# Half-sequence stages with two buffer slots for the RG-LRU gates and decays

## The chip, the cores and the metric

The kernel runs as one program on the 8 cores of one Trainium2 chip. Cores 0 to 3 each take one latent sequence of 1024 tokens, cores 4 to 7 each take four context sequences of 256 tokens; all run the same instructions on different data. The metric is the device time of the slowest core in microseconds (us). Engines are named as in the profile: PE is TensorE (matmul), ACT is ScalarE, DVE is VectorE, POOL is GpSimd, SP is SyncE.

## The reference

Two layers of a hybrid backbone are computed. Each has an attention branch, a recurrent branch (RG-LRU) and a convolution branch, which are merged, and then a feed-forward part. The change touches the recurrent branch alone, which for each direction d is:

```python
xb = _dwconv(xb, lp['lru_conv_w'], lp['lru_conv_b'], LRU_CONV // 2)      # width 4
...
r = jax.nn.sigmoid(jnp.einsum('btnc,ncd->btnd', xblk, lp['lru_wa'][d]) + lp['lru_ba'][d])
i = jax.nn.sigmoid(jnp.einsum('btnc,ncd->btnd', xblk, lp['lru_wx'][d]) + lp['lru_bx'][d])
log_a = -LRU_C * jax.nn.softplus(-lp['lru_lambda'][d]) * r
a = jnp.exp(log_a)
b = jnp.sqrt(-jnp.expm1(2.0 * log_a)) * (i * xf)
h = _linear_scan(a, b, h0[:, d], reverse=(d == 1))       # h_t = a_t * h_(t-1) + b_t
```

The two directions are summed; the final states are an output.

## The kernel before

Activations are kept with channels on the 128 partitions and the 1024 tokens along the free dimension. The 512 recurrent channels are four chunks of 128 (`c` = 0 to 3), and a chunk's tokens are four segments of 256 (`NSEG`, `SEG`) or two halves of 512 (`th`), the size of a PSUM bank.

`Prog.add` records every operation with the keys that it reads and writes, and `Prog.emit` writes each engine's operations in the order in which the program recorded them, with a wait on a semaphore wherever an operation needs another one's end. Nothing reorders: the order of the code is the order on each engine, and an engine that waits holds up all that is behind it. PSUM banks are handed out in turn, seven of them (`next_bank`); a matmul group waits until the bank's last readers are done. Helpers record most operations, so the profile shows them under a helper's line: L367 for ACT, L370 for DVE's two-operand operations, L374 for DVE's and POOL's operations with a scalar, L392 for matmul groups. L833 is the scan.

The stage that the change touches lies between attention and merge, once in each layer (lines 773 to 844). For each chunk:

- PE convolves the chunk (8 matmuls), and ACT writes the result twice (Identity): `xl` in float32, `xlb` in bfloat16 for the gate matmuls.
- For each direction `d`: PE makes the four gate matmuls (two gates, two halves). ACT takes four Sigmoids of 128x512 into `Rb` and `Ib`. DVE scales `Rb` by the channel's decay constant (L806). ACT takes Exp of it into `Ab`, Exp of twice it into `Sb`, and Sqrt(1 - Sb) in place, each 128x1024. DVE multiplies `Ib` by `xl` (L811) and `Sb` by `Ib` (L812), then runs four scans of 256 with a 128x1 operation between them (the state carried over, times a flag that is 0 on context cores), and copies the final states to `fin`.
- DVE adds the two directions' states, `H0` and `H1`, into `lruT` (L842). `H1` is the same memory as `Rb`, so the next chunk's first Sigmoid waits for this addition.
- PE runs the conformer convolution of the same chunk number (`conf_conv`, 62 matmuls with diagonal matrices that POOL has built), and ACT writes its two halves to `cvo`.

When all four chunks are done, the layer norm of `cvo` and the merge follow.

Sigmoid, Exp and Sqrt do not lie in one table of ACT: the trace has an ACT_TABLE_LOAD instruction wherever the kind changes. Identity is taken in whatever table is there.

Of the kernel before, what the change touches and what calls it, by code (L numbers as in the profile page):

```python
# [176 lines left out]
def build_program(stop_after=None, taps=()):  # L177
    nc = bass.Bass("TRN2", target_bir_lowering=False)
    es = ExitStack()
    P = Prog()  # L180
# [167 lines left out]
    def PB(b):  # L348
        return psum[:, b, :]
# [11 lines left out]
    def act(out, in_, func, r, w, bias=None, scale=None):  # L361
        kw = {}
        if bias is not None:
            kw["bias"] = bias
        if scale is not None:
            kw["scale"] = scale
        return P.add("act", lambda e: e.activation(out=out, in_=in_, func=func, **kw), r=r, w=w)  # L367

    def dve_tt(out, in0, in1, op, r, w, eng="dve"):
        return P.add(eng, lambda e: e.tensor_tensor(out=out, in0=in0, in1=in1, op=op), r=r, w=w)  # L370

    def dve_ts(out, in0, s1, op0, r, w, s2=None, op1=None, eng="dve"):
# [75 lines left out]
    for l in range(DEPTH):  # L448
# [290 lines left out]
        o = 0  # L739
        xl = AF32(o, [128, T]); o += 4096  # L740
        xlb = ABF(o, [128, T]); o += 2048
        Rb = AF32(o, [128, T]); o += 4096
        Ab = AF32(o, [128, T]); o += 4096
        Sb = AF32(o, [128, T]); o += 4096
        Ib = AF32(o, [128, T]); o += 4096
        H0 = AF32(o, [128, T]); o += 4096
        H1 = Rb
        lru_end = o
        cdg = ABF(o, [128, 2, 31, 128]); o += 2 * 31 * 256
        cvo = AF32(o, [128, 4, T]); o += 16384  # L750
# [2 lines left out]
        def cdg_build(c, fence=()):  # L753
            for k in range(31):
                dve_ts(cdg[:, c % 2, k, :], identb[:], V(l, "cw", k * 4 + c, 1), ALU.mult, ["identb", "vecs"],
                       (list(fence) if k == 0 else []) + [akey(("cdg", c % 2, k))], eng="pool")
# [13 lines left out]

        cdg_build(0, att_fence)
        cdg_build(1)
        for c in range(4):
            xv = xbpad[:, c, :].rearrange("p (s t) -> p s t", s=NSEG)
            cb = []
            for th in range(2):
                b = next_bank()
                cb.append(b)
                mm_group(b, [(lrudg[:, k * 4 + c, :], xv[:, 2 * th:2 * th + 2, k:k + SEG]) for k in range(4)],
                         r=[("xbpad", c, 0), ("xbpad", c, 1), ("xbpad_h", c, 0), ("xbpad_h", c, 1)] +  # L780
                           [("lrudg", k * 4 + c) for k in range(4)])
            for th in range(2):
                tsl = slice(th * 512, (th + 1) * 512)
                act(xl[:, tsl], PB(cb[th]), AF.Identity, [pskey(cb[th]), "vecs"],
                    (att_fence if (c == 0 and th == 0) else []) + [akey(("xl", th))], bias=V(l, "lcb", c, 1))
                act(xlb[:, tsl], PB(cb[th]), AF.Identity, [pskey(cb[th]), "vecs"], [akey(("xlb", th))],
                    bias=V(l, "lcb", c, 1))
            for d in range(2):
                Hd = H0 if d == 0 else H1
                hk = "H%d" % d  # L790
                gb = {}
                for gt in range(2):
                    for th in range(2):
                        b = next_bank()
                        gb[(gt, th)] = b
                        mm_group(b, [(lruw[:, (d * 2 + gt) * 4 + c, :], xlb[:, th * 512:(th + 1) * 512])],
                                 r=["lruw", ("xlb", th)])
                RK = [akey(("R", 0)), akey(("R", 1))]
                for th in range(2):
                    tsl = slice(th * 512, (th + 1) * 512)  # L800
                    act(Rb[:, tsl], PB(gb[(0, th)]), AF.Sigmoid, [pskey(gb[(0, th)]), "vecs"],
                        [("R", th)] + ([("H1", s_) for s_ in range(NSEG)] if th == 0 else []),
                        bias=V(l, "lba", d * 4 + c, 1))
                    act(Ib[:, tsl], PB(gb[(1, th)]), AF.Sigmoid, [pskey(gb[(1, th)]), "vecs"], [akey(("I", th))],
                        bias=V(l, "lbx", d * 4 + c, 1))
                dve_ts(Rb, Rb, der[:, 32 + d * 4 + c:33 + d * 4 + c], ALU.mult, RK + [("der", 4)], RK)  # L806
                act(Ab, Rb, AF.Exp, RK, [akey("A")])
                act(Sb, Rb, AF.Exp, RK, [akey("S")], scale=2.0)
                act(Sb, Sb, AF.Sqrt, ["S"], ["S"], bias=1.0, scale=-1.0)
                IK = [("I", 0), ("I", 1)]  # L810
                dve_tt(Ib, Ib, xl, ALU.mult, IK + [("xl", 0), ("xl", 1)], IK)  # L811
                dve_tt(Sb, Sb, Ib, ALU.mult, ["S"] + IK, ["S"])  # L812
                order = range(NSEG) if d == 0 else range(NSEG - 1, -1, -1)
                prev = None
                for s_ in order:
                    seg = slice(s_ * SEG, (s_ + 1) * SEG)
                    if prev is None:
                        init = h0t[:, l * 8 + d * 4 + c:l * 8 + d * 4 + c + 1]
                        ik = ["h0t"]
                    else:  # L820
                        col = (prev + 1) * SEG - 1 if d == 0 else prev * SEG
                        init = initb[:, s_:s_ + 1] if d == 0 else initb[:, 4 + s_:5 + s_]
                        dve_ts(init, Hd[:, col:col + 1], flag[:, 0:1], ALU.mult, [akey((hk, prev)), "flag"],
                               [("initb", d, s_)])
                        ik = [("initb", d, s_)]
                    if d == 0:
                        o_, a_, b_ = Hd[:, seg], Ab[:, seg], Sb[:, seg]
                    else:
                        lo, hi = s_ * SEG, (s_ + 1) * SEG
                        o_ = Hd[:, lo:hi][:, ::-1]  # L830
                        a_ = Ab[:, lo:hi][:, ::-1]
                        b_ = Sb[:, lo:hi][:, ::-1]
                    P.add("dve", lambda e, o_=o_, a_=a_, b_=b_, init=init: e.tensor_tensor_scan(  # L833
                        out=o_, data0=a_, data1=b_, initial=init, op0=ALU.mult, op1=ALU.add),
                        r=["A", "S"] + ik, w=[akey((hk, s_))] + (RK if d == 1 else []))
                    prev = s_
                hv = Hd.rearrange("p (s t) -> p s t", s=NSEG)
                colsel = SEG - 1 if d == 0 else 0
                fv = fin[:, :].rearrange("p (s x) -> p s x", s=NSEG)[:, :, d * 4 + c:d * 4 + c + 1]
                P.add("dve", lambda e, fv=fv, hv=hv, colsel=colsel: e.tensor_copy(out=fv, in_=hv[:, :, colsel:colsel + 1]),  # L840
                      r=[(hk, s_) for s_ in range(NSEG)], w=[("fin", d, c)])
            dve_tt(lruT[:, c, :], H0, H1, ALU.add, [("H0", s_) for s_ in range(4)] + [("H1", s_) for s_ in range(4)],  # L842
                   [("lruT", c)])
            conf_conv(c)
        fb = next_bank()
# [513 lines left out]
```

How the kernel before makes its waits and increments, by code:

```python
        def run(e, name):  # L128
            known = {}
            for op in per_eng[name]:
                waits = {}
                for d in op.deps:
                    p = ops[d]
                    if p.chan is not None:
                        key = ("c", p.chan)
                        val = 16 * p.cord
                    else:
                        if p.eng == "pe" and name == "pe":
                            continue
                        key = ("e", p.eng)
                        val = p.sigcount
                    if known.get(key, 0) >= val:
                        continue
                    if waits.get(key, 0) < val:
                        waits[key] = val
                for key, val in waits.items():
                    sem = csem[key[1]] if key[0] == "c" else esem[key[1]]
                    e.wait_ge(sem, val)
                    known[key] = val
                ins = op.fn(e)
                if op.chan is not None:
                    ins.then_inc(csem[op.chan], 16)
                elif op.sig:
                    ins.then_inc(esem[name], 1)
```

## Time and profile before

| | us |
|---|---|
| timed runs of the kernel before, median of 2 | 2092.24 (2080.55 and 2103.93) |
| the profiled execution, its own time | 1922.13 |
| its span, slowest core (core 5) | 1920.6 |
| spans of the 8 cores | 1912.1 to 1920.6 |
| RG-LRU stage of the first layer, first `xl` write to the end of the last `lruT` addition | 311.27 to 434.80 |
| the same of the second layer | 1226.31 to 1348.80 |

| busy over the span | us | share |
|---|---|---|
| PE | 1547.4 | 81% |
| ACT | 782.1 | 41% |
| DVE | 769.8 | 40% |
| POOL | 435.7 | 23% |

A row of the timeline gives the start of an instruction in us from the span's start, the time from its start to its end (or to the end of the last of several, "x4"), engine, line, operation, output and inputs by the program's names, and the shape. In brackets stands how long the engine had been idle before it and what ended the wait. `sb_arena` is the memory in which `xl`, `Rb`, `Ab`, `Sb`, `Ib`, `H0` and `cvo` lie; `ps` is PSUM. Rows of groups end in busy time, mean ns of one, and the idle time before them with what ended it. Shares of busy time are means over stages with different limits, so they don't say what a stage is worth.

### The profile page before, as it was taken

What the parts mean: (1) busy time and instruction counts of PE and PEld (TensorE: products, weight loads), DVE (VectorE), ACT (ScalarE), POOL (GpSimd) and SP (SyncE); (2) the same over time, 40 slices, a digit from 0 to 9 for tenths busy, and PEclk for the clock granted to TensorE, in tenths of its full rate; (3) what the DMA queues carried; (4) which work ended last, traced back from release to release, by engine and by line L of the source; (5) the groups of instructions that cost most, each with busy time, mean ns of one, the idle gap of its engine ahead of it and who ended that gap; (6) DMA issues with size and microseconds to landing.
All of it is one profiled execution on the core that took longest, in us unless ns stands there. A gap on an engine that the chain in (4) does not pass through costs nothing.

```text
span 1920.6 us, 23477 instructions; the slowest of 8 cores (1912.1 to 1920.6 us)
## 1 busy us (share of the span) xinstructions
PE 1547.4 (81%) x7602; PEld 675.2 (35%) x7602; DVE 769.8 (40%) x1082; ACT 782.1 (41%) x1112; POOL 435.7 (23%) x763
## 2 busy tenths in 40 slices
PE   2299997666998299999909999766699929999992
PEld 1144332222443144444404433222244304444442
DVE  0061565554444422221255256545544442222125
ACT  1303666774222543431150366677422254334114
POOL 1400015701321132321330001470132113332100
PEclk7599998887999699999959999878799959999996
DMA  9945541002876144437914564100187613434612
GB/s 172 143 67 89 84 54 10 8 2 20 80 79 81 22 56 56 58 40 83 140 22 70 84 97 47 18 6 3 15 81 78 86 22 47 64 49 42 61 15 88
DMA packets 222486, 112.27 MB, mean 58 GB/s; under 512 B 128096, under 2 KB 219680, under 8 KB 222368
## 3 DMA queue, kind: packets, MB, share of 16 engines
q0 software_dynamic: 211792, 98.64, 42.0%
q1 hardware_dynamic: 10576, 12.13, 2.0%
q8 instruction: 65, 1.06, 0.2%
q14 instruction: 53, 0.43, 0.1%
HBM read 203.06 MB, written 6.32 MB: 109 GB/s over the span
## 4 chain that ended last, share of the span: by engine, by line
PE 72%; DVE 9%; ACT 8%; issue 4%; DMA 4%; POOL 2%; DVEq 0%; ACTq 0%; POOLq 0%; SPq 0%
PE ps L392 63%; ACT sb_arena L367 4%; PE ps L711 4%; DVE sb_xT L370 3%; PE ps L712 2%; DMA sb_wsl<-w_mod 2%; DVE sb_arena L370 2%; ACT sb_hT L367 2%; DVE sb_arena L833 2%; ACT L367 1%; POOL sb_arena L374 1%; PE ps L879 1%; PE ps L461 1%; DMA sb_maskb<-maskb 1%; PE ps L880 1%
## 5 line engine op out<-in xcount | busy, mean ns | idle before, releaser
L392 PE MATMUL ps<-sb_hT,sb_wsl 128*128 128x512 bf16 x2976 | 666.0, 383 | 77.0 <-ACT sb_hT L367 77.0
L392 PEld LDWEIGHTS ps<-sb_hT,sb_wsl 128*128 128x128 bf16 x2976 | 294.1, 99 | 436.7 <-issue 93.4
L367 ACT ACTIVATE sb_arena<-ps,sb_vecs 128x512 f32<-128x512 f32 (+1 forms) x296 | 195.5, 687 | 216.8 <-PE ps L392 162.8
L374 POOL TENSOR_SCALAR sb_arena<-sb_identb,sb_vecs 128x128 bf16<-128x128 bf16 x512 | 208.4, 425 | 226.4 <-PE ps L392 177.9
L392 PE MATMUL ps<-sb_arena 128*128 128x512 bf16 (+3 forms) x816 | 217.6, 364 | 0.7 <-ACT sb_arena L367 0.7
L1061 ACT ACTIVATE sb_arena<-ps 128x512 bf16<-128x512 f32 x176 | 105.7, 600 | 224.6 <-PE ps L392 224.6
L367 ACT ACTIVATE sb_arena<-ps 128x256 bf16<-128x256 f32 (+4 forms) x224 | 102.7, 460 | 222.8 <-PE ps L392 99.4
L374 DVE TENSOR_SCALAR sb_arena<-sb_arena,sb_flag 128x3 bf16<-128x3 bf16 x176 | 39.7, 305 | 304.9 <-ACT sb_arena L1061 304.9
L370 DVE TENSOR_TENSOR sb_arena<-sb_arena 128x512 bf16<-128x512 f32 (+3 forms) x144 | 125.7, 877 | 88.3 <-ACT sb_arena L367 77.5
L392 PE MATMUL ps<-sb_upad,sb_arena 128*128 128x512 bf16 x496 | 124.1, 415 | 16.0 <-POOL sb_arena L374 13.9
L392 PEld LDWEIGHTS ps<-sb_arena 128*128 128x128 bf16 x816 | 78.9, 97 | 151.6 <-issue 85.4
L367 ACT ACTIVATE sb_arena<-sb_xT 128x1024 bf16<-128x1024 f32 x32 | 33.0, 1054 | 221.4 <-PE ps L880 164.4
L335 POOL DMA_DIRECT2D sb_wsl<-w_merge x48 | 42.2, 891 | 339.6 <-PE ps L392 286.8
L370 DVE TENSOR_TENSOR sb_arena<-ps,sb_arena 128x512 f32<-128x512 f32 x96 | 66.3, 692 | 130.1 <-PE ps L392 94.2
L367 ACT ACT_TABLE_LOAD x66 | 84.7, 1283 | 74.3 <-DVE sb_arena L374 28.7
L379 DVE SCALAR_TENSOR_TENSOR sb_xT<-ps,sb_der,sb_xT 128x512 f32<-128x512 f32 x64 | 48.1, 751 | 160.2 <-PE ps L392 160.2
L717 DVE RECIPROCAL sb_arena<-sb_arena 64x512 f32<-64x512 f32 x32 | 107.1, 3347 | 3.7 <-DVE sb_arena L374 0.5
L711 PE MATMUL ps<-sb_arena 128*64 128x512 bf16 (+3 forms) x288 | 101.2, 352 | 3.8 <-ACT sb_arena L367 3.8
L367 ACT ACTIVATE sb_arena<-ps,sb_ctxb 128x512 bf16<-128x512 f32 x128 | 85.4, 686 | 32.5 <-PE ps L392 29.6
L712 PE MATMUL ps<-sb_arena,sb_onesb 128*64 128x512 bf16 (+3 forms) x288 | 94.3, 328 | 0.0
L392 PE MATMUL ps<-sb_confT,sb_wsl 128*128 128x512 bf16 x256 | 67.4, 387 | 24.0 <-ACT sb_confT L367 24.0
L392 PEld LDWEIGHTS ps<-sb_upad,sb_arena 128*128 128x128 bf16 x496 | 50.9, 104 | 89.8 <-issue 40.8
(101 smaller groups left out, 1527.6 us busy)
## 6 DMA issues: line engine op xcount, KB each, us to landing
sb_wsl<-w_mod POOLq DMA_DIRECT2D x24, 1024.0 KB, 9.6
sb_wsl<-ffn_w_up POOLq DMA_DIRECT2D x44, 512.0 KB, 7.7
sb_wsl<-w_in_ext POOLq DMA_DIRECT2D x12, 1024.0 KB, 11.2
sb_wsl<-w_merge POOLq DMA_DIRECT2D x48, 256.0 KB, 6.1
sb_wsl<-ffn_w_down POOLq DMA_DIRECT2D x16, 704.0 KB, 7.9
sb_wsl<-w_branch POOLq DMA_DIRECT2D x48, 128.0 KB, 7.0
sb_arena<-x SPq DMA_DIRECT2D x8, 512.0 KB, 9.0
sb_wsl<-w_out POOLq DMA_DIRECT2D x4, 1024.0 KB, 11.2
```

Of the source, the lines that this page charges most:

```text
L335: P.add("pool", (lambda e, dst=dst, src=src: e.dma_start(out=dst, in_=src)), w=[("w", s, pi)], chan="w%d_%d" % (s, pi))
L367: return P.add("act", lambda e: e.activation(out=out, in_=in_, func=func, **kw), r=r, w=w)
L370: return P.add(eng, lambda e: e.tensor_tensor(out=out, in0=in0, in1=in1, op=op), r=r, w=w)
L374: return P.add(eng, lambda e: e.tensor_scalar(out=out, in0=in0, scalar1=s1, scalar2=0.0, op0=op0, op1=ALU.add), r=r, w=w)
L379: return P.add(eng, lambda e: e.scalar_tensor_tensor(out=out, in0=in0, scalar=scalar, in1=in1, op0=op0, op1=op1), r=r, w=w)
L392: ins = e.matmul(outap, lt, rh, start=(i == 0), stop=(i == n - 1))
L461: ins = e.matmul(PB(MODB)[:, col:col + 1], wv[:, kc, n4 * 128:(n4 + 1) * 128], scond[:, kc:kc + 1], start=(kc == 0), stop=(kc == 7))
L711: e.matmul(o_n, vv, ptv, start=first, stop=last)
L712: return e.matmul(o_d, onesb[:, 0:64], ptv, start=first, stop=last)
L717: P.add("dve", lambda e, r_=r_: e.reciprocal(out=r_, in_=r_), r=[("rd", par)], w=[("rd", par)])
L833: P.add("dve", lambda e, o_=o_, a_=a_, b_=b_, init=init: e.tensor_tensor_scan(out=o_, data0=a_, data1=b_, initial=init, op0=ALU.mult, op1= ...
L1061: P.add("act", lambda e, dst=dst, src=src: e.activation(out=dst, in_=src, func=AF.Copy), r=[pskey(bk), "ur_init"], w=[akey(("ur", slot, hv ...
```

## The change

The full-length buffers `Rb`, `Ab`, `Sb`, `Ib` (1024 float32 a partition each) become two slots of 512 each (`RS`, `AS`, `SS`, `IS`), and the work of a chunk and direction is recorded half by half: gate matmuls, Sigmoids, scaling, Exps, Sqrt, products and two scans of one half, then those of the other. The forward direction takes halves 0, 1 and the backward direction 1, 0. Slots alternate from stage to stage. `H1` moves from the memory of `Rb` to that of `xl`, and so the backward scan of a half writes over that half of `xl`, and the next chunk's `xl` waits for the `lruT` addition.

```diff
-        Rb = AF32(o, [128, T]); o += 4096
-        Ab = AF32(o, [128, T]); o += 4096
-        Sb = AF32(o, [128, T]); o += 4096
-        Ib = AF32(o, [128, T]); o += 4096
+        RS = AF32(o, [128, 2, 512]); o += 4096
+        AS = AF32(o, [128, 2, 512]); o += 4096
+        SS = AF32(o, [128, 2, 512]); o += 4096
+        IS = AF32(o, [128, 2, 512]); o += 4096
...
-        H1 = Rb
+        H1 = xl
...
+                ths = (0, 1) if d == 0 else (1, 0)
+                prev = None
+                for th in ths:
+                    st_ = lru_it["i"] % 2
+                    lru_it["i"] += 1
+                    tsl = slice(th * 512, (th + 1) * 512)
+                    Rb, Ab, Sb, Ib = RS[:, st_, :], AS[:, st_, :], SS[:, st_, :], IS[:, st_, :]
+                    gbk = []
+                    for gt in range(2):
                         b = next_bank()
-                        gb[(gt, th)] = b
-                        mm_group(b, [(lruw[:, (d * 2 + gt) * 4 + c, :], xlb[:, th * 512:(th + 1) * 512])],
-                                 r=["lruw", ("xlb", th)])
...
+                        gbk.append(b)
+                        mm_group(b, [(lruw[:, (d * 2 + gt) * 4 + c, :], xlb[:, tsl])], r=["lruw", ("xlb", th)])
+                    act(Rb, PB(gbk[0]), AF.Sigmoid, [pskey(gbk[0]), "vecs"], [akey(("R", st_))],
                         bias=V(l, "lba", d * 4 + c, 1))
...
+                    act(Ib, PB(gbk[1]), AF.Sigmoid, [pskey(gbk[1]), "vecs"], [akey(("I", st_))],
                         bias=V(l, "lbx", d * 4 + c, 1))
...
+                    dve_ts(Rb, Rb, der[:, 32 + d * 4 + c:33 + d * 4 + c], ALU.mult, [("R", st_), ("der", 4)],
+                           [("R", st_)])
+                    act(Ab, Rb, AF.Exp, [("R", st_)], [akey(("A", st_))])
+                    act(Sb, Rb, AF.Exp, [("R", st_)], [akey(("S", st_))], scale=2.0)
+                    act(Sb, Sb, AF.Sqrt, [("S", st_)], [("S", st_)], bias=1.0, scale=-1.0)
+                    dve_tt(Ib, Ib, xl[:, tsl], ALU.mult, [("I", st_), ("xl", th)], [("I", st_)])
+                    dve_tt(Sb, Sb, Ib, ALU.mult, [("S", st_), ("I", st_)], [("S", st_)])
+                    segs = (2 * th, 2 * th + 1) if d == 0 else (2 * th + 1, 2 * th)
+                    for s_ in segs:
...
+                            r=[("A", st_), ("S", st_)] + ik,
+                            w=[akey((hk, s_))] + ([("xl", th)] if d == 1 else []))
```

How the instructions stand on ACT, from the last Exps of chunk 0 to the first ones of chunk 1 in the first layer. Rows of 128x512 from `ps` are, in turn, the two `cvo` writes, `xl` and `xlb` of both halves, and the Sigmoids; rows from `sb_arena` alone are two Exps and a Sqrt. The waits name the engine whose semaphore is waited for. Before:

```order
L367 ACTIVATE sb_arena<-sb_arena 128x1024 [waits s_dve]
L367 ACTIVATE sb_arena<-sb_arena 128x1024
L367 ACTIVATE sb_arena<-sb_arena 128x1024 [waits s_act]
L367 ACTIVATE sb_arena<-ps,sb_vecs 128x512 [waits s_pe] x2
L367 ACTIVATE sb_arena<-ps,sb_vecs 128x512 [waits s_dve,s_pe]
L367 ACTIVATE sb_arena<-ps,sb_vecs 128x512 [waits s_act]
L367 ACTIVATE sb_arena<-ps,sb_vecs 128x512 [waits s_pe]
L367 ACTIVATE sb_arena<-ps,sb_vecs 128x512 [waits s_act]
L367 ACTIVATE sb_arena<-ps,sb_vecs 128x512 [waits s_dve,s_pe]
L367 ACTIVATE sb_arena<-ps,sb_vecs 128x512 [waits s_pe]
L367 ACTIVATE sb_arena<-ps,sb_vecs 128x512
L367 ACTIVATE sb_arena<-ps,sb_vecs 128x512 [waits s_pe]
```

The same place in the changed kernel:

```order
L367 ACTIVATE sb_arena<-sb_arena 128x512 [waits s_dve]
L367 ACTIVATE sb_arena<-sb_arena 128x512
L367 ACTIVATE sb_arena<-sb_arena 128x512 [waits s_act]
L367 ACTIVATE sb_arena<-ps,sb_vecs 128x512 [waits s_pe] x2
L367 ACTIVATE sb_arena<-ps,sb_vecs 128x512 [waits s_pe,s_dve]
L367 ACTIVATE sb_arena<-ps,sb_vecs 128x512 [waits s_act]
L367 ACTIVATE sb_arena<-ps,sb_vecs 128x512 [waits s_pe]
L367 ACTIVATE sb_arena<-ps,sb_vecs 128x512 [waits s_act]
L367 ACTIVATE sb_arena<-ps,sb_vecs 128x512 [waits s_pe] x2
L367 ACTIVATE sb_arena<-sb_arena 128x512 [waits s_dve]
L367 ACTIVATE sb_arena<-sb_arena 128x512
L367 ACTIVATE sb_arena<-sb_arena 128x512 [waits s_act]
```

Two Sigmoids now stand between the groups of Exp, Exp, Sqrt where four stood, and the DVE wait of the first Sigmoid (for `lruT`, the memory of `H1`) is now one of the first `xl` write, four instructions earlier.

DVE in the backward direction of chunk 0, before: the scaling of `Rb`, the two products, four scans (order prints a scan as SCALAR_TENSOR_TENSOR) with the carried state between them, and the copy of the final states.

```order
L374 TENSOR_SCALAR sb_arena<-sb_arena,sb_der 128x1024
L370 TENSOR_TENSOR sb_arena<-sb_arena 128x1024 x2
L833 SCALAR_TENSOR_TENSOR sb_arena<-sb_arena,sb_h0t 128x256
L374 TENSOR_SCALAR sb_initb<-sb_arena,sb_flag 128x1
L833 SCALAR_TENSOR_TENSOR sb_arena<-sb_arena,sb_initb 128x256
L374 TENSOR_SCALAR sb_initb<-sb_arena,sb_flag 128x1
L833 SCALAR_TENSOR_TENSOR sb_arena<-sb_arena,sb_initb 128x256
L374 TENSOR_SCALAR sb_initb<-sb_arena,sb_flag 128x1
L833 SCALAR_TENSOR_TENSOR sb_arena<-sb_arena,sb_initb 128x256
L840 COPY sb_fin<-sb_arena 128x4
```

The same direction in the changed kernel:

```order
L374 TENSOR_SCALAR sb_arena<-sb_arena,sb_der 128x512
L370 TENSOR_TENSOR sb_arena<-sb_arena 128x512 x2
L832 SCALAR_TENSOR_TENSOR sb_arena<-sb_arena,sb_h0t 128x256
L374 TENSOR_SCALAR sb_initb<-sb_arena,sb_flag 128x1
L832 SCALAR_TENSOR_TENSOR sb_arena<-sb_arena,sb_initb 128x256
L374 TENSOR_SCALAR sb_arena<-sb_arena,sb_der 128x512
L370 TENSOR_TENSOR sb_arena<-sb_arena 128x512 x2
L374 TENSOR_SCALAR sb_initb<-sb_arena,sb_flag 128x1
L832 SCALAR_TENSOR_TENSOR sb_arena<-sb_arena,sb_initb 128x256
L374 TENSOR_SCALAR sb_initb<-sb_arena,sb_flag 128x1
L832 SCALAR_TENSOR_TENSOR sb_arena<-sb_arena,sb_initb 128x256
L840 COPY sb_fin<-sb_arena 128x4
```

The second half's scaling stands behind the first half's two scans, and the last two scans behind that half's products.

## Rows read from the trace of the kernel before

**Rows 1.** The page's first line.

```profile
span 1920.6 us, 23477 instructions; the slowest of 8 cores (1912.1 to 1920.6 us)
```

**Rows 2.** Busy time by stretch (both stages): us; busy us and count per engine, PEclk.

```profile
311.27:434.80 123.53, 81.99 (x305) 31.64 (x305) 62.08 (x92) 89.99 (x105) 59.63 (x126) 0.82 0.04 4
1226.31:1348.80 122.49, 80.55 (x305) 31.20 (x305) 61.16 (x92) 89.99 (x105) 59.69 (x126) 0.77 0.04 4
```

**Rows 3.** Groups by shape, ACT, first stage: count, busy us, mean ns, idle before.

```profile
L367 ACT ACT_TABLE_LOAD x24 | 30.8, 1283 | 25.4 <-DVE sb_arena L374 14.5 <-DVE sb_lruT L370 10.2
...
L367 ACT ACTIVATE sb_arena<-sb_arena 128x1024 f32<-128x1024 f32 x24 | 24.5, 1051 | 0.2
```

**Rows 4.** Timeline of ACT: one chunk's turn from forward to backward and on (chunk 1).

```profile
354.01 1.06 ACT L367 ACTIVATE sb_arena<-sb_arena 128x1024 f32<-128x1024 f32 x1
355.08 1.28 ACT L367 ACT_TABLE_LOAD   x1
356.38 2.42 ACT L367 ACTIVATE sb_arena<-ps,sb_vecs 128x512 f32<-128x512 f32 x4
361.88 1.28 ACT L367 ACT_TABLE_LOAD   x1 [3.08 <-DVE sb_arena L374]
363.18 2.00 ACT L367 ACTIVATE sb_arena<-sb_arena 128x1024 f32<-128x1024 f32 x2
365.26 1.28 ACT L367 ACT_TABLE_LOAD   x1
366.55 1.06 ACT L367 ACTIVATE sb_arena<-sb_arena 128x1024 f32<-128x1024 f32 x1
367.51 3.96 ACT L367 ACTIVATE sb_arena<-ps,sb_vecs 128x512 f32<-128x512 f32 x6
375.56 1.28 ACT L367 ACT_TABLE_LOAD   x1 [4.08 <-DVE sb_lruT L370]
```

**Rows 5.** Timeline of DVE, the same turn.

```profile
355.24 1.23 DVE L370 TENSOR_TENSOR sb_arena<-sb_arena 128x1024 f32<-128x1024 f32 x1 [4.67 <-ACT sb_arena L367]
356.56 0.75 DVE L833 TENSOR_TENSOR_SCAN sb_arena<-sb_arena,sb_h0t 128x256 f32<-128x256 f32 x1
357.42 0.21 DVE L374 TENSOR_SCALAR sb_initb<-sb_arena,sb_flag 128x1 f32<-128x1 f32 x1
357.74 0.75 DVE L833 TENSOR_TENSOR_SCAN sb_arena<-sb_arena,sb_initb 128x256 f32<-128x256 f32 x1
...
360.94 0.17 DVE L840 COPY sb_fin<-sb_arena 128x4 f32<-128x4 f32 x1
361.05 0.75 DVE L374 TENSOR_SCALAR sb_arena<-sb_arena,sb_der 128x1024 f32<-128x1024 f32 x1
...
374.01 1.41 DVE L370 TENSOR_TENSOR sb_lruT<-sb_arena 128x1024 bf16<-128x1024 f32 x1
```

**Rows 6.** Groups by shape over the whole span, ACT: the nearest half-size operation.

```profile
L367 ACT ACTIVATE sb_arena<-sb_arena 128x512 f32<-128x512 f32 x24 | 15.1, 629 | 9.9 <-DVE sb_arena L376 8.8
```

**Rows 7.** Groups by shape over the whole span, DVE: the nearest half-size operations.

```profile
L370 DVE TENSOR_TENSOR sb_arena<-sb_arena 128x512 f32<-128x512 f32 x32 | 22.2, 693 | 3.7 <-DVE sb_arena L370 0.5
...
L376 DVE TENSOR_SCALAR sb_arena<-sb_arena 128x512 f32<-128x512 f32 x12 | 5.1, 427 | 1.6 <-DVE sb_arena L379 0.5
```

**Rows 8.** Timeline of ACT and DVE: start and end of the first layer's stage.

```profile
311.27 2.83 ACT L367 ACTIVATE sb_arena<-ps,sb_vecs 128x512 f32<-128x512 f32 x4 [6.53 <-POOL sb_arena L374]
314.12 1.28 ACT L367 ACT_TABLE_LOAD   x1
315.41 2.42 ACT L367 ACTIVATE sb_arena<-ps,sb_vecs 128x512 f32<-128x512 f32 x4
...
433.58 1.22 DVE L370 TENSOR_TENSOR sb_lruT<-sb_arena 128x1024 bf16<-128x1024 f32 x1
```

**Rows 9.** Timeline of PE: gate matmuls of chunk 0, the conformer convolutions of chunks 0 and 2.

```profile
314.35 3.15 PE L392 MATMUL ps<-sb_arena,sb_lruw 128*128 128x512 bf16 x7 [0.88 <-ACT sb_arena L367]
...
323.37 15.23 PE L392 MATMUL ps<-sb_upad,sb_arena 128*128 128x512 bf16 x62 [5.88 <-POOL sb_arena L374]
...
378.84 16.49 PE L392 MATMUL ps<-sb_upad,sb_arena 128*128 128x512 bf16 x62 [0.75 <-POOL sb_arena L374]
```

More of the change, by code:

```diff
@@ L772, in build_program @@
         cdg_build(1)
+        lru_it = {"i": 0}
         for c in range(4):
@@ L790, in build_program @@
                 hk = "H%d" % d
-                gb = {}
-                for gt in range(2):
-                    for th in range(2):
-                        b = next_bank()
-                        gb[(gt, th)] = b
-                        mm_group(b, [(lruw[:, (d * 2 + gt) * 4 + c, :], xlb[:, th * 512:(th + 1) * 512])],
-                                 r=["lruw", ("xlb", th)])
[L798 to L802, printed above, removed]
+                ths = (0, 1) if d == 0 else (1, 0)
@@ L803, in build_program @@
                         bias=V(l, "lba", d * 4 + c, 1))
-                    act(Ib[:, tsl], PB(gb[(1, th)]), AF.Sigmoid, [pskey(gb[(1, th)]), "vecs"], [akey(("I", th))],
+                    act(Ib, PB(gbk[1]), AF.Sigmoid, [pskey(gbk[1]), "vecs"], [akey(("I", st_))],
                         bias=V(l, "lbx", d * 4 + c, 1))
-                dve_ts(Rb, Rb, der[:, 32 + d * 4 + c:33 + d * 4 + c], ALU.mult, RK + [("der", 4)], RK)
-                act(Ab, Rb, AF.Exp, RK, [akey("A")])
-                act(Sb, Rb, AF.Exp, RK, [akey("S")], scale=2.0)
@@ L809, in build_program @@
[L809 to L836, printed above, removed]
@@ new lines, in build_program @@
+                    dve_tt(Sb, Sb, Ib, ALU.mult, [("S", st_), ("I", st_)], [("S", st_)])
+                    segs = (2 * th, 2 * th + 1) if d == 0 else (2 * th + 1, 2 * th)
+                    for s_ in segs:
+                        lo = (s_ - 2 * th) * SEG
+                        if prev is None:
+                            init = h0t[:, l * 8 + d * 4 + c:l * 8 + d * 4 + c + 1]
+                            ik = ["h0t"]
+                        else:
+                            col = (prev + 1) * SEG - 1 if d == 0 else prev * SEG
+                            init = initb[:, s_:s_ + 1] if d == 0 else initb[:, 4 + s_:5 + s_]
+                            dve_ts(init, Hd[:, col:col + 1], flag[:, 0:1], ALU.mult, [akey((hk, prev)), "flag"],
+                                   [("initb", d, s_)])
+                            ik = [("initb", d, s_)]
+                        o_ = Hd[:, s_ * SEG:(s_ + 1) * SEG]
+                        a_ = Ab[:, lo:lo + SEG]
+                        b_ = Sb[:, lo:lo + SEG]
+                        if d == 1:
+                            o_, a_, b_ = o_[:, ::-1], a_[:, ::-1], b_[:, ::-1]
+                        P.add("dve", lambda e, o_=o_, a_=a_, b_=b_, init=init: e.tensor_tensor_scan(
+                            out=o_, data0=a_, data1=b_, initial=init, op0=ALU.mult, op1=ALU.add),
+                            r=[("A", st_), ("S", st_)] + ik,
+                            w=[akey((hk, s_))] + ([("xl", th)] if d == 1 else []))
+                        prev = s_
@@ L840, in build_program @@
                 P.add("dve", lambda e, fv=fv, hv=hv, colsel=colsel: e.tensor_copy(out=fv, in_=hv[:, :, colsel:colsel + 1]),
-                      r=[(hk, s_) for s_ in range(NSEG)], w=[("fin", d, c)])
-            dve_tt(lruT[:, c, :], H0, H1, ALU.add, [("H0", s_) for s_ in range(4)] + [("H1", s_) for s_ in range(4)],
+                      r=[(hk, s_) for s_ in range(NSEG)] + ([("xl", 0), ("xl", 1)] if d == 1 else []),
+                      w=[("fin", d, c)])
+            dve_tt(lruT[:, c, :], H0, H1, ALU.add,
+                   [("H0", s_) for s_ in range(4)] + [("H1", s_) for s_ in range(4)] + [("xl", 0), ("xl", 1)],
                    [("lruT", c)])
```

## Prediction

> **What bounds the kernel now.** The page gives one execution of 1922.13 us with a span of 1920.6 [rows 1]. The changed code runs only in the two RG-LRU stages, so I read those first, as stretches cut at the first `xl` write and the end of the last `lruT` addition: 123.53 and 122.49 us [rows 2], 246 us in all, 13% of the span. That is the most the change can touch. In the first of them ACT is busy 89.99 us, PE 81.99, DVE 62.08: no engine is full, so the stage is set by a chain that goes back and forth. The groups by shape say what ACT is busy with: 24 table loads of 1283 ns, 30.8 us, a third of its time, and idle time before them that ends on DVE [rows 3].
>
> The timelines of ACT and DVE show the chain. Take chunk 1. Sqrt of the forward direction ends at 355.07 and DVE's product starts 0.17 later [rows 4, 5]. DVE then has four scans in a row, and only behind them, at 361.05, the scaling of `Rb` that the next direction's Exps wait for. ACT has meanwhile loaded the Sigmoid table and done its four Sigmoids (to 358.80), and is idle 3.08 us until the scaling ends. Then come load, two Exps, load, Sqrt: 361.88 to 367.61, 5.73 us in which DVE has next to nothing on the path. From Sqrt to Sqrt it is 12.54 us, about half DVE's, half ACT's, and they hardly overlap. At the chunk's end ACT waits again, 4.08 us, for `lruT` at 374.01 [rows 4, 5]. PE's convolutions lie beside all this: from 378.84 it is 16.49 us [rows 9] out of a chunk of some 30.
>
> **The change, part by part.** Times below run from the end of a Sqrt. The order shows that DVE still puts a half's scaling behind the previous half's scans, and ACT still puts Sigmoids directly behind the Sqrt before. So the two slots allow an overlap, but the recorded order gives none that the old kernel lacked: ACT's Sigmoids already ran under DVE's scans. What changes is what each link costs.
>
> *DVE's link, per half.* 0.17 to the product, which is now 128x512: 0.69 [rows 7], to 0.86. Scan at 0.95 (gap 0.09, as from 356.47 to 356.56), ends 1.70; carried state 1.81 to 2.02; scan 2.13 to 2.88 [rows 5]. The next scaling starts 0.10 later, lasts 0.43 [rows 7], ends 3.41; ACT follows at 3.50. In a direction's second half there is one more carried state ahead of the first scan (0.32) and the copy to `fin` (0.10): 3.92.
>
> *ACT's link, per half.* Under DVE's link it does load 1.30 and two Sigmoids 1.21 (half of 2.42), done at 2.51: hidden, with one microsecond to spare. Then load to first Exp 1.30, two half Exps, load 1.29, half Sqrt. Two whole Exps took 2.00 and 0.08 to the next load [rows 4], at 1.05 each [rows 3], so neighbours overlap by 0.10; two of 0.63 [rows 6] make 1.16 and 0.08. With Sqrt at 0.63 the link is 1.30 + 1.24 + 1.29 + 0.63 = 4.46, where the whole one was 5.73. Halving the length saves only 1.27, because 2.6 of it is table loads, and the link now runs twice.
>
> So a half takes 3.50 + 4.46 = 7.96 us within a direction and 3.92 + 4.46 = 8.38 into the next direction.
>
> *From chunk to chunk.* Last scan ends at 3.20, `lruT` starts at 3.39 and takes 1.22 to 1.41 [rows 5, 8]; with the hop ACT goes on at 4.8. Before, the `cvo`, `xl` and `xlb` writes (six in 3.96) ran ahead of this wait [rows 4]; now `H1` lies in `xl` and the four `xl` and `xlb` writes come behind it: 2.85, then load 1.30, first Sigmoid 0.61, hop 0.10, scaling 0.43, hop 0.09 (the second Sigmoid beside it) and ACT's link 4.46. That is 9.84 from the first `xl` write and 14.64 from Sqrt to Sqrt. The gate matmuls (the same eight in a chunk) lie under the writes and the load.
>
> *Sum.* A layer starts with 9.84, has three chunks of 7.96 + 8.38 + 7.96 + 14.64 = 38.94, the last chunk's 24.30, and the end, 3.39 + 1.22 = 4.61 to the end of `lruT`: 155.6 us. Against 123.5 and 122.5 that is +32.0 and +33.1, together +65 us. As a check on where it comes from: the loads go from 24 to 48 a layer, and 48 more in all at 1.283 are 62 us. Shorter ends and starts give a few us back, the later `xl` and the wait on DVE take them.
>
> *The rule on switching.* [Rows 4] show a load at each change of function, 1.30 from its start to the first Exp, and nothing of that size ahead of it. The Trainium skill (page ScalarE: Activation LUTs, section Table sets: the hidden batching unit) says to do all work of one table set before switching; this change does the opposite, and the trace agrees with the rule's sense, not with its price. The page (section What ACT_TABLE_LOAD costs) puts a switch at 2.66 us, load and drain; by it the 48 more would cost 128 us instead of 62 and the time would be 66 above the forecast, 2223. No such drain stands ahead of the load at 365.26, so the measurement decides and this gets no chance.
>
> *Bounds.* Half-size Exp and Sqrt don't occur before. Below, half of the whole one (0.53); above, the four `xl` writes' 0.71 each [rows 8]; I take 0.63, the row nearest in shape and place. Over 96 such instructions that is -10 to +8. The half product (0.61 to 0.69) and scaling (0.38 to 0.45) give -4 to +1 over 32 halves. Hops between engines were 0.08 to 0.17; another 0.1 in each half would add 3. Sum: +50 to +77.
>
> *Work at no cost.* PE's convolution ends some 17 us into a chunk of 39, so cover grows; at half clock (0.45 each, as seven gate matmuls took 3.15 [rows 9]) it needs 27.9 and still fits. POOL's diagonal matrices and the weight transfers keep their places in the order and gain time. ACT and DVE prices don't move with PE's clock: four Sigmoids took 2.42 at both gate speeds [rows 4, 8].
>
> **Which time the sum is added to.** On the profiled execution: 1922 + 65 = 1987, 3.4% more. The two timed runs of before stand at 2080.55 and 2103.93, some 170 us above it. No row says where these 170 lie; as the stage hangs on ACT and DVE, I add the same 65 to the median: 2092 + 65 = 2157, 3.1% more. With +50 to +77 and the 12 us by which the two runs differ from their median, the forecast's own range is 2130 to 2181.
>
> **Rivals.**
> 1. *The overlap is real and all waits go.* For it: two slots, and ACT idle 25.4 us before loads [rows 3]. Against: DVE's recorded order. Then ACT's own work bounds: 1.30 + 1.21 + 4.46 = 6.97 a half, 27.9 for four, with 3.96 of writes 31.8 a chunk, which is above the 30 of now. A layer is 9.84 + 3 x 31.8 + 3 x 6.97 + 4.61 = 131, +7 and +8: 2107, within 2%. So not even this is faster; to get there the loads themselves would have to stay at 24.
> 2. *PE sets the stage in the timed runs.* In the stages the granted clock was 0.82 and 0.77 of full, a mix of 1.2 and 2.4 GHz [rows 2], and the timed runs are slower overall. If PE stays at 1.2 GHz there, the old chunk is 62 + 8 matmuls at 0.45, 31.5, and from `xl` to the third Sigmoid 2.85 + 1.30 + 1.82, in all 37.5. The new one stays 38.9: +1.4 in each of 8 chunks, +11: 2103, no difference. It decides once the old chunk's PE chain passes its 30 us, at about 0.34 a matmul. Against: the convolutions ran at 0.25 to 0.27 [rows 9].
> 3. *The faster side: the 170 us aren't the kernel's.* If the changed kernel is timed at the level of the profiled execution and the old one isn't, it reads 1987, 5% below the median. It decides as soon as more than 65 of the 170 stay away.
>
> **How the numbers follow.** Forecast 0.72, rival 1 0.06, rival 2 0.11, rival 3 0.08, and 0.03 for no change at all for a reason I don't see. Predicted: 2157. The range reaches from rival 2, less some us, to above the forecast's own: 2098 to 2185. It leaves out rival 3, the unseen reason and a twentieth of the forecast, under 0.2. A change under 2%, 42 us, is about what a measurement here cannot tell from none: faster 0.08, same 0.06 + 0.11 + 0.03 = 0.20; slower the forecast's 0.72.
>
> **What would show it.** In the profile of the changed kernel: 48 table loads a layer's stage at 1.28; the stage 155 us instead of 123; within a direction ACT idle about 1.0 before each Exp load, ended by DVE's scaling; Sqrt to Sqrt 8.0 and 8.4; ACT busy over 120 us of it. Wrong would be: fewer loads (the sum falls by 1.28 each), Exp loads that don't wait (rival 1), convolutions at 0.45 a matmul with ACT waiting for PE (rival 2), a gap ahead of each load, or a change outside the two stages.

## The result and the profile after

Kernel against kernel, the change costs 3.3%: the ratio of the times is 1.0333, 95% interval 1.0320 to 1.0347. The profiled execution takes 1987.31 us against 1922.13, 65 more, which is the number that the sum gave (1987). The prediction was made for the median of the timed runs, and over the eleven of the changed kernel that is 2026.52 (1984.86 to 2164.63), below the predicted range. In some executions of either kernel the cores of one die show a lower granted clock and take longer (the changed kernel took 2164.63 us with cores 4 to 7 at 0.80 to 0.81 and cores 0 to 3 at 0.89 to 0.91), and the ratio leaves such runs out. Of the ten timed runs of the kernel before, the two known ahead of the prediction took 2080.55 and 2103.93, a later one 2050.73 and the seven others 1920.01 to 1923.36; their median is 1922.05.

The page's first line of the changed kernel (before: [rows 1]):

```profile
span 1985.7 us, 23711 instructions; the slowest of 8 cores (1975.4 to 1985.7 us)
```

The two stages, cut as before at the first `xl` write and the end of the last `lruT` addition. The columns are those of [rows 2]: length, then busy us and count for PE, PE's weight loads, DVE, ACT and POOL, the granted clock, DMA:

```profile
309.01:463.76 154.75, 78.22 (x305) 30.30 (x305) 63.34 (x116) 125.73 (x153) 54.79 (x126) 0.73 0.03 3
1259.12:1413.35 154.23, 76.38 (x305) 29.82 (x305) 63.22 (x116) 125.73 (x153) 54.90 (x126) 0.75 0.03 3
```

The stages are 31.2 and 31.7 us longer, 63 of the 65. DVE is busy for about as long as before, ACT for 35.7 us more: it is now busy 81% of a stage, where it was 73%. The groups by shape of ACT in the first stage say with what (before: [rows 3]):

```profile
L367 ACT ACT_TABLE_LOAD x48 | 61.6, 1283 | 14.1 <-DVE sb_arena L374 12.3
L367 ACT ACTIVATE sb_arena<-ps,sb_vecs 128x512 f32<-128x512 f32 x48 | 30.7, 682 | 17.4 <-DVE sb_lruT L370 10.7 <-POOL sb_arena L374 6.5
L367 ACT ACTIVATE sb_arena<-sb_arena 128x512 f32<-128x512 f32 x48 | 28.4, 624 | 0.4
```

There are 48 loads of 1283 ns instead of 24. They alone are 61.6 us, half of ACT's time. Exp and Sqrt have become 48 instructions of 624 ns instead of 24 of 1051, which is 4 us more for the same elements. The idle time before loads has fallen from 25.4 to 14.1 us, but 10.2 of the 25.4 was the wait for `lruT` [rows 3], which now stands, with 10.7, before the `xl` writes.

One chunk on ACT, from the Sqrt of its first half on (timeline, as [rows 4]):

```profile
357.62 0.63 ACT L367 ACTIVATE sb_arena<-sb_arena 128x512 f32<-128x512 f32 x1
358.26 1.28 ACT L367 ACT_TABLE_LOAD   x1
359.56 1.26 ACT L367 ACTIVATE sb_arena<-ps,sb_vecs 128x512 f32<-128x512 f32 x2
361.60 1.28 ACT L367 ACT_TABLE_LOAD   x1 [0.78 <-DVE sb_arena L374]
362.89 1.15 ACT L367 ACTIVATE sb_arena<-sb_arena 128x512 f32<-128x512 f32 x2
364.12 1.28 ACT L367 ACT_TABLE_LOAD   x1
365.41 0.63 ACT L367 ACTIVATE sb_arena<-sb_arena 128x512 f32<-128x512 f32 x1
...
373.75 0.63 ACT L367 ACTIVATE sb_arena<-sb_arena 128x512 f32<-128x512 f32 x1
...
381.92 0.63 ACT L367 ACTIVATE sb_arena<-sb_arena 128x512 f32<-128x512 f32 x1
382.45 1.25 ACT L367 ACTIVATE sb_arena<-ps,sb_vecs 128x512 f32<-128x512 f32 x2
387.06 2.83 ACT L367 ACTIVATE sb_arena<-ps,sb_vecs 128x512 f32<-128x512 f32 x4 [3.36 <-DVE sb_lruT L370]
...
396.37 0.63 ACT L367 ACTIVATE sb_arena<-sb_arena 128x512 f32<-128x512 f32 x1
```

From the end of one Sqrt to the next it is 7.79, 8.34, 8.17 and, into the next chunk, 14.45 us. In each step two loads stand between the wait for DVE and the end of Sqrt, 2.6 of the 4.4 us there.

PE is no part of it (timeline of PE, one chunk; idle time in brackets):

```profile
388.67 1.01 PE L392 MATMUL ps<-sb_arena,sb_lruw 128*128 128x512 bf16 x2 [18.36 <-ACT sb_arena L367]
...
392.61 14.12 PE L392 MATMUL ps<-sb_upad,sb_arena 128*128 128x512 bf16 x62
```

It waits 18.36 us for ACT ahead of a chunk's gate matmuls, and its 62 convolution matmuls take 14.12 us, no longer than before [rows 9].

### The profile page after: what moved, and what is told of

It is laid out like the page before. It is cut to its first block, busy times and chain, and to the rows that moved or that the text cites. A ratio compares the mean times of both kernels' runs of the same rounds, so it can differ in the third digit from the quotient of the medians.

```text
span 1985.7 us, 23711 instructions; the slowest of 8 cores (1975.4 to 1985.7 us)
## 1 busy us (share of the span) xinstructions
PE 1539.1 (78%) x7602; PEld 672.1 (34%) x7602; DVE 773.0 (39%) x1130; ACT 853.0 (43%) x1208; POOL 426.2 (21%) x763
## 4 chain that ended last, share of the span: by engine, by line
PE 67%; ACT 12%; DVE 9%; issue 5%; DMA 5%; POOL 2%; DVEq 0%; ACTq 0%; SPq 0%; POOLq 0%
PE ps L392 58%; ACT sb_arena L367 6%; PE ps L711 4%; ACT L367 3%; DVE sb_xT L370 3%; PE ps L712 2%; DMA sb_wsl<-w_mod 2%; ACT sb_hT L367 2%; DVE sb_arena L370 2%; DVE sb_arena L832 1%; DMA sb_wsl<-ffn_w_down 1%; PE ps L881 1%; DMA sb_maskb<-maskb 1%; PE ps L461 1%; DVE sb_arena L374 1%
## 5 line engine op out<-in xcount | busy, mean ns | idle before, releaser
L374 POOL TENSOR_SCALAR sb_arena<-sb_identb,sb_vecs 128x128 bf16<-128x128 bf16 x512 | 198.8, 406 | 247.1 <-PE ps L392 178.7
L370 DVE TENSOR_TENSOR sb_arena<-sb_arena 128x512 f32<-128x512 f32 (+3 forms) x176 | 129.8, 740 | 141.6 <-ACT sb_arena L367 130.5
L367 ACT ACT_TABLE_LOAD x114 | 146.3, 1283 | 52.0 <-DVE sb_arena L374 24.2
L367 ACT ACTIVATE sb_arena<-sb_xT 128x1024 bf16<-128x1024 f32 x32 | 32.5, 1051 | 223.0 <-PE ps L882 165.9
L392 PE MATMUL ps<-sb_upad,sb_arena 128*128 128x512 bf16 x496 | 114.7, 392 | 13.4 <-ACT sb_arena L367 13.4
L392 PE MATMUL ps<-sb_arena,sb_lruw 128*128 128x512 bf16 x64 | 29.3, 610 | 111.1 <-ACT sb_arena L367 111.1
L367 ACT ACTIVATE sb_arena<-sb_arena 128x512 f32<-128x512 f32 (+1 forms) x128 | 80.2, 652 | 16.6 <-DVE sb_arena L376 9.1
```

## The experiments

All ratios are to the kernel before, which ran on the same chip between them; the changed kernel stands at 1.0333.

### Fewer loads: functions grouped over both halves

The loop over halves is taken apart: each of Sigmoids, scalings, Exps, Sqrts, the products and the scans goes over both halves before the next begins. The number of loads falls to that of the kernel before; the order on DVE changes with it, so this experiment does not move the loads alone.

```diff
-                for th in ths:
-                    st_ = lru_it["i"] % 2
...
+                for st_, th in enumerate(ths):
...
                     act(Ib, PB(gbk[1]), AF.Sigmoid, [pskey(gbk[1]), "vecs"], [akey(("I", st_))],
                         bias=V(l, "lbx", d * 4 + c, 1))
+                for st_, th in enumerate(ths):
...
                     dve_ts(Rb, Rb, der[:, 32 + d * 4 + c:33 + d * 4 + c], ALU.mult, [("R", st_), ("der", 4)],
                            [("R", st_)])
+                for st_, th in enumerate(ths):
...
                     act(Ab, Rb, AF.Exp, [("R", st_)], [akey(("A", st_))])
                     act(Sb, Rb, AF.Exp, [("R", st_)], [akey(("S", st_))], scale=2.0)
+                for st_, th in enumerate(ths):
...
                     act(Sb, Sb, AF.Sqrt, [("S", st_)], [("S", st_)], bias=1.0, scale=-1.0)
...
```

> The changed kernel with each direction's functions in groups: four Sigmoids, four Exps, two Sqrts over the two half-length slots, everything else in halves as changed. 24 table loads a layer instead of 48. Theory (doubled loads on the chain between Sqrt and Sqrt are the loss): forward to backward about 12.3 us from Sqrt to Sqrt, chunk to chunk 19.7 because xl still waits for lruT, together about +10 us on the kernel before, ratio 1.005 (0.995 to 1.012). Rival (the loads lie hidden and the loss is in DVE's order or in the memory of H1): the ratio stays at 1.025 or above.

Measured: 1.0036 (1.0023 to 1.0049). ACT in the second chunk:

```profile
351.82 1.15 ACT L367 ACTIVATE sb_arena<-sb_arena 128x512 f32<-128x512 f32 x2
...
358.85 1.28 ACT L367 ACT_TABLE_LOAD   x1 [2.15 <-DVE sb_arena L374]
...
363.65 1.15 ACT L367 ACTIVATE sb_arena<-sb_arena 128x512 f32<-128x512 f32 x2
364.70 1.25 ACT L367 ACTIVATE sb_arena<-ps,sb_vecs 128x512 f32<-128x512 f32 x2
372.18 2.82 ACT L367 ACTIVATE sb_arena<-ps,sb_vecs 128x512 f32<-128x512 f32 x4 [6.23 <-DVE sb_lruT L370]
...
383.55 1.15 ACT L367 ACTIVATE sb_arena<-sb_arena 128x512 f32<-128x512 f32 x2
```

From the end of the last Sqrt of one direction to the next, 11.83 us; into the next chunk 19.90. Some 57 us are back with 48 loads fewer in all, although the halves, the two slots and the memory of `H1` are as in the change. The waits on DVE are longer than in the changed kernel (2.15 and 6.23 against 0.70 to 1.44 between halves and 3.36 to 3.76 between chunks), and it is faster all the same: less waiting on ACT was no sign of a better schedule.

### The memory of H1

`H1` lies behind `cvo`, and the scans and `lruT` no longer hold the key of `xl`.

```diff
-        H1 = xl
...
+        H1 = AF32(o, [128, T]); o += 4096
...
```

> The changed kernel with H1 in 4 KB of its own, so that the next chunk's xl doesn't wait for lruT; 48 loads a layer as changed. Theory (the memory of H1 is a small part): the writes run under DVE's last scans, 14.6 to about 11.0 us from chunk to chunk, six times, -22 us, ratio 1.022. Rival (putting H1 into xl is most of the loss): 1.005 or below. If the later xl were hidden: 1.033, unchanged.

Measured: 1.0221 (1.0206 to 1.0236), 21.5 us below the changed kernel. The six writes now follow the Sqrt at once, with no wait:

```profile
341.16 0.63 ACT L367 ACTIVATE sb_arena<-sb_arena 128x512 f32<-128x512 f32 x1
341.70 3.97 ACT L367 ACTIVATE sb_arena<-ps,sb_vecs 128x512 f32<-128x512 f32 x6
345.69 1.28 ACT L367 ACT_TABLE_LOAD   x1
```

So the later `xl` is a third of the loss of 64 us, and the rest remains.

### Scaling ahead of the last scan

The scaling of stage `i + 1` is recorded between the two scans of stage `i`; its gate matmuls and Sigmoids stand ahead of these scans.

```diff
+                for si, s_ in enumerate(segs):
+                    if si == 1 and i + 1 < 4:
+                        scaling(i + 1)
                     lo = (s_ - 2 * th) * SEG
...
```

> The changed kernel with the scaling of the next half recorded ahead of the last scan of this half, within a chunk; same instructions. Theory (ACT's own work then sets a half, 6.97 us instead of 7.96 and 8.38): about -3.4 us in each of 8 chunks, -27 us, ratio 1.019, and no idle ACT ahead of the Exp loads within a chunk. Rival (the loss is that DVE's order keeps the two slots from overlapping): 1.005 or below. If something else than DVE's scaling were waited for: 1.033.

Measured: 1.0254, 1.0197 to 1.0312. The interval is wide because it takes in a run of 1986.91; the other three in it, 1961.74, 1961.83 and 1966.02, are on average 1.0225 of those of the kernel before (mean 1919.96). The expected 1.019 was missed by a little, with that run or without. ACT in the second chunk:

```profile
361.49 0.63 ACT L367 ACTIVATE sb_arena<-sb_arena 128x512 f32<-128x512 f32 x1
362.14 1.28 ACT L367 ACT_TABLE_LOAD   x1
363.43 1.27 ACT L367 ACTIVATE sb_arena<-ps,sb_vecs 128x512 f32<-128x512 f32 x2
364.79 1.28 ACT L367 ACT_TABLE_LOAD   x1
366.08 1.15 ACT L367 ACTIVATE sb_arena<-sb_arena 128x512 f32<-128x512 f32 x2
367.31 1.28 ACT L367 ACT_TABLE_LOAD   x1
368.60 0.63 ACT L367 ACTIVATE sb_arena<-sb_arena 128x512 f32<-128x512 f32 x1
```

From Sqrt to Sqrt it is 7.11 us without any wait: the two slots now overlap within a chunk (the longest wait left there is 0.17), and 3.8 of the 7.11 are table loads. The theory had 6.97 for a half and so 3.4 us saved in each chunk; in the trace this chunk takes 36.07 us (from the end of the last Sqrt ahead of it, 340.35, to the end of its own last one, 376.42), 2.7 less than the 38.75 above, and eight times 2.7 is 21 us, about what the three runs show.

### One load in three taken away

```diff
-                    act(Sb, Sb, AF.Sqrt, [("S", st_)], [("S", st_)], bias=1.0, scale=-1.0)
+                    act(Sb, Sb, AF.Exp, [("S", st_)], [("S", st_)], scale=-1.0)
```

> The changed kernel with the Sqrt replaced by an Exp of the negative of the same input, so the result is not the reference's: the work of ACT stays the same but no table is changed between Exp and the replaced Sqrt, 32 loads a layer instead of 48. Theory (each such load is on the path with 1.29 us): 32 fewer in all, -41 us, ratio 1.012. Rival (loads hidden beside DVE): 1.033, unchanged.

Measured: 1.0115 (1.0098 to 1.0132), 42 us below the changed kernel. The third Exp now follows the second without a load (timeline of ACT, core 3):

```profile
334.26 1.28 ACT L367 ACT_TABLE_LOAD   x1 [0.82 <-DVE sb_arena L374]
335.56 1.87 ACT L367 ACTIVATE sb_arena<-sb_arena 128x512 f32<-128x512 f32 x3
```

The trace has 80 loads instead of 114, 32 of the 34 in the stages and one behind each, in the layer norm. That makes 1.23 us for each of the 34, or 1.31 for each of the 32, against 1.28 that a load takes: nothing of these loads was hidden. Work and order are otherwise the same, so this is the run that prices a load by itself.

### Grouped functions and H1 in its own memory

Both edits of the first two experiments together.

> Functions in groups per direction (24 loads a layer) and H1 in its own memory, on the changed kernel's half-length slots. Theory (loads and the memory of H1 are separate prices that add, and half-length scans and products give a little back): chunk to chunk the six writes, a load and four Sigmoids, 7.7, then 6.2 to the end of Sqrt, 13.9 instead of 19.8, six times, -35 us on the grouped kernel, so about 28 us below the kernel before, ratio 0.985 (0.978 to 0.993). Rival (halves are slower in themselves): 1.00 or above.

Measured: 0.9870 (0.9851 to 0.9890). With the loads back at 24 a layer and the writes out of DVE's way it is 25 us faster than the kernel before, whose Sigmoids had to wait for `lruT` too: 10.2 us in a stage [rows 3]. How much of the 25 is that wait and how much the halves wasn't separated; the kernel before with `H1` in its own memory was not run. The two prices more than add: on the grouped kernel the memory of `H1` is worth 32 us, against 21.5 above. The waits for `lruT` differ by about that much: in the two stages 30.9 us in the grouped kernel, 21.1 in the changed one.

### Full overlap with all 48 loads

Scaling ahead of the last scan and `H1` in its own memory.

> 48 loads a layer as changed, but scaling ahead of the last scan and H1 in its own memory, so that ACT hardly waits. Theory (ACT's own work with 48 loads is the floor, 27.9 a chunk and the writes): chunk to chunk 11.0 instead of 14.9, -23 us on the kernel with early scaling, ratio 1.009, still not below the kernel before. Rival (once the slots overlap, the loads are paid for): below 1.000.

Measured: 1.0114 (1.0097 to 1.0132). This is the change as its name has it, with the waits gone, and it is still 22 us slower than the kernel before. ACT in the second chunk:

```profile
339.31 0.63 ACT L367 ACTIVATE sb_arena<-sb_arena 128x512 f32<-128x512 f32 x1
339.84 3.96 ACT L367 ACTIVATE sb_arena<-ps,sb_vecs 128x512 f32<-128x512 f32 x6
343.82 1.28 ACT L367 ACT_TABLE_LOAD   x1
...
371.69 0.63 ACT L367 ACTIVATE sb_arena<-sb_arena 128x512 f32<-128x512 f32 x1
```

None of its rows shows a wait, and yet from the end of one chunk's last Sqrt to the next it is 32.38 us, where the old chunk took some 30. So ACT's own work is the floor, and the 12 loads of a chunk, 15.4 of the 32.38, have put it above the old chunk.

### The loads alone, added to the kernel before

```diff
-                act(Ab, Rb, AF.Exp, RK, [akey("A")])
-                act(Sb, Rb, AF.Exp, RK, [akey("S")], scale=2.0)
-                act(Sb, Sb, AF.Sqrt, ["S"], ["S"], bias=1.0, scale=-1.0)
+                for th in range(2):
+                    tsl = slice(th * 512, (th + 1) * 512)
+                    act(Ab[:, tsl], Rb[:, tsl], AF.Exp, RK, [akey(("A", th))])
+                    act(Sb[:, tsl], Rb[:, tsl], AF.Exp, RK, [akey(("S", th))], scale=2.0)
+                    act(Sb[:, tsl], Sb[:, tsl], AF.Sqrt, [("S", th)], [("S", th)], bias=1.0, scale=-1.0)
...
```

> The kernel before, full length on DVE and H1 where it was, with one part of the change alone: Exp, Exp, Sqrt of a direction recorded for one half and then for the other. Loads go from 24 to 40 a layer, all 32 more on the path. Theory (loads on the path are the loss): ACT's link from the first load to the last Sqrt goes from 5.73 to about 8.9 us (two more loads of 1.29, and 0.6 for three more instructions' fixed time), +3.2 in each of 16 directions, +51 us, ratio 1.027 (1.022 to 1.032). Rival (a load costs nothing beside DVE): only the instructions' fixed time, 1.005.

Measured: 1.0285 (1.0216 to 1.0354), median 1967.7. The ratio lies above what four of the five runs give, 1967.28 to 1968.73 against 1919.00 to 1921.39 of the kernel before, which is 1.0247 or 47 us; the fifth took 1996.92. One direction's link on ACT (second chunk, core 3):

```profile
351.06 1.28 ACT L367 ACT_TABLE_LOAD   x1 [0.39 <-DVE sb_arena L374]
352.36 1.15 ACT L367 ACTIVATE sb_arena<-sb_arena 128x512 f32<-128x512 f32 x2
353.58 1.28 ACT L367 ACT_TABLE_LOAD   x1
354.88 0.63 ACT L367 ACTIVATE sb_arena<-sb_arena 128x512 f32<-128x512 f32 x1
355.52 1.28 ACT L367 ACT_TABLE_LOAD   x1
...
359.34 0.63 ACT L367 ACTIVATE sb_arena<-sb_arena 128x512 f32<-128x512 f32 x1
```

It is 8.91 us where it was 5.73 [rows 4]. Put into the old kernel with none of the rest, the turns between Exp and Sqrt, with the three more instructions that they bring, cost 47 us, three quarters of what the whole change costs. Taken out of the new one (the first experiment) they give 57 of the 64 back.

### The opposite: 12 loads a layer

Full length, a chunk's functions grouped over both directions: eight Sigmoids, four Exps with the decay constant in their scale (the decays in the place of `Rb`), two Sqrts, then products and scans with the states in the place of `Ib`. `lru_in` is the width-4 convolution with the `xl` writes.

```diff
+            for gt in range(2):
+                for d in range(2):
+                    for th in range(2):
...
+            for d in range(2):
+                act(Sd[d], Rd[d], AF.Exp, RK[d] + [("der", 6)], [akey(("S", d))], scale=der[:, 48 + q:49 + q])
+                act(Rd[d], Rd[d], AF.Exp, RK[d] + [("der", 4)], RK[d], scale=der[:, 32 + q:33 + q])
+            for d in range(2):
+                act(Sd[d], Sd[d], AF.Sqrt, [("S", d)], [("S", d)], bias=1.0, scale=-1.0)
...
+            if c < 3:
+                lru_in(c + 1)
```

> The opposite of the change: full length, and one group of all eight Sigmoids of a chunk, one of its four Exps, one of its two Sqrts, so 12 loads a layer; the decay constant goes into the Exp's scale, so DVE's scaling is gone; the states lie in the memory of the input gates; the next chunk's first convolution stands ahead of the conformer convolution on PE. Theory (a load and a turn between ACT and DVE are what a chunk consists of): 23 us from Sqrt to Sqrt of neighbouring chunks instead of 30, the stage about 98 us instead of 123, -50 us in all, ratio 0.974 (0.965 to 0.985). Rival (the convolutions on PE or POOL's matrices for them set the stage once ACT is faster): 0.99 or above, with ACT waiting for PE.

Measured: 0.9796 (0.9777 to 0.9815), median 1881.35: faster than both kernels, and 39 us faster than the one before. The stage is 104.28 us (307.06 to 411.34), not the expected 98. ACT in the third chunk:

```profile
350.90 3.96 ACT L367 ACTIVATE sb_arena<-ps,sb_vecs 128x512 f32<-128x512 f32 x6
356.05 1.28 ACT L367 ACT_TABLE_LOAD   x1 [1.19 <-DVE sb_arena L824]
357.35 1.27 ACT L367 ACTIVATE sb_arena<-ps,sb_vecs 128x512 f32<-128x512 f32 x2
362.32 3.82 ACT L367 ACTIVATE sb_arena<-ps,sb_vecs 128x512 f32<-128x512 f32 x6 [3.71 <-DVE sb_arena L824]
```

ACT now waits for the scans (L824), because the Sigmoids write where the scans read, and behind the first chunk 6.04 us for PE, whose convolution had waited 4.74 us for POOL's matrices. So the rival's wait was there, above all in one chunk of four. The edit has several parts (fewer loads, no scaling on DVE, another order on PE, other memory for the states), which weren't tried one by one.

## Why the prediction was right or wrong

*What bounds the kernel.* Right. The time went into the two stages (63 of 65 us), and within them into the chain between ACT and DVE.

*DVE's link and ACT's link.* Right to a few tenths. Predicted from Sqrt to Sqrt 7.96, 8.38, 7.96 and 14.64, measured 7.79, 8.34, 8.17 and 14.45; the stage 155.6, measured 154.75 and 154.23. Small terms missed in opposite directions. The scaling takes 0.50 on average, not 0.43, but it may start before the scan ahead of it has ended, not 0.10 behind it (section on the hardware). The carried state at the head of a direction's second half also starts before the product ahead of it has ended, and puts the scan off by 0.13, not by 0.32. Two Sigmoids took 1.27 and not 1.21: half of a row of four counts the overlap of neighbours once too often. So ACT's idle time within a direction was 0.70 to 1.36, on average 0.87, instead of 1.0.

*The price of a load.* Right, and shown from both sides: 1.23 to 1.31 us for each one taken out of the changed kernel, 8.91 against 5.73 us for a link with two more in the old one. The 2.66 us a switch of the Trainium skill (ScalarE: Activation LUTs, What ACT_TABLE_LOAD costs) are not what a switch costs here. The Trainium skill's rule on that page (Table sets: the hidden batching unit), to finish one table set before the next, agrees with the runs: 48, 24 and 12 loads a layer gave 1.0333, 1.0000 and 0.9796, the last with other edits beside it.

*The memory of H1.* Right: 21.5 us, against -22 expected when it was undone.

*Rival 1, full overlap.* It did not happen in the changed kernel, and where it was made to happen its price was near: the prediction gave +15 us (2107), the kernel with the waits gone stands at +22, as a half took 7.11 and not 6.97. Its conclusion that not even this is faster holds.

*Rival 2, PE sets the stage.* Wrong: in the profiled execution the 62 matmuls took 14.12 us in a chunk of 39, and PE waits for ACT. The timed runs on which the ratio rests lie 64 us apart, where this rival had 11.

*Which time the sum is added to.* This is the step that failed. The sum of +65 was measured as +65 on the profiled execution and as +64 between the timed runs on which the ratio rests (1984.86 to 1986.36 against 1920.01 to 1923.36). But the prediction set it on the median of two runs, 2092, against a profiled execution that stood 170 us lower and agreed with neither of the two. "No row says where these 170 lie" was true; the step taken from it, that they belong to the kernel's time, was not: seven of the eight runs of the same kernel that followed took 1920 to 1923. What lengthened the two is not on record for them. Rival 3, with 0.08, had named the other reading and its number, 1987. The measured median lies at neither level: 2026.52 is the sixth of eleven runs, the lowest of the six that lie above 1987, so where it fell between 1987 and 2157 says nothing about the change. A sum made from one execution is best given on that execution's time. The gap to two runs that differ from each other by 23 us should have been read as possibly the runs' own, with the range reaching down to the sum.

## What to carry to other kernels

Before a stage is cut into smaller pieces to overlap two engines, count what each piece repeats whole: here a table load for each change of function on ACT, 1.28 us, against the 0.4 us by which an Exp of half the length is shorter. Look at whose order holds the waiting instruction back: here two slots overlapped within a chunk only once the scaling was recorded ahead of the scan, and that gave back some 20 us of 64. And check what else uses the memory that an alias moves to, for the wait moves with it.

## What the runs showed of the hardware

DVE instructions that don't depend on each other overlapped at their ends. In the changed kernel (timeline of DVE, second direction of the first chunk):

```profile
337.93 0.75 DVE L832 TENSOR_TENSOR_SCAN sb_arena<-sb_arena,sb_initb 128x256 f32<-128x256 f32 x1
338.60 0.46 DVE L374 TENSOR_SCALAR sb_arena<-sb_arena,sb_der 128x512 f32<-128x512 f32 x1
...
343.75 0.69 DVE L370 TENSOR_TENSOR sb_arena<-sb_arena 128x512 f32<-128x512 f32 x1 [4.09 <-ACT sb_arena L367]
344.36 0.21 DVE L374 TENSOR_SCALAR sb_initb<-sb_arena,sb_flag 128x1 f32<-128x1 f32 x1
```

The scaling starts at 338.60, the scan ahead of it ends at 338.68; the carried state starts 0.08 before the product's end. A product and the scan that needs it stand 0.09 apart [rows 5].

A table load waited with the instruction that it stands ahead of: in [rows 4] ACT is idle 3.08 us and only then loads, although the load needs nothing of DVE's. The loads of this kind were not hidden under the wait. Whether a load can be had earlier, by an instruction of the next function that waits for nothing, wasn't tried.

An Exp with its scale taken from memory was longer: 1144 ns in the kernel with 12 loads (its groups by shape), 1051 [rows 3] with a constant.

```profile
L367 ACT ACTIVATE sb_arena<-sb_arena,sb_der 128x1024 f32<-128x1024 f32 x16 | 17.9, 1144 | 0.8
```
